# rstd's row through DRAM instead of diagonal products, and gate rows turned by transposes in a hybrid decoder layer

## The diff under test

A row of 1024 floats in DRAM is added. ScalarE's queue stores rstd (128x8, token on the partition) into it, element by element, and loads it back to all partitions. `rstd_rows`, the diagonal product on VectorE and two copies on ScalarE are removed. The gate rows (`gx`) are turned by eight transposes into both banks of `pCV`, and VectorE sums the four pieces with one reduction. The table of ones that summed them is gone from `gc`.

```diff
-GD_RAW, GD_LOGS, GD_WEIGHTS, GD_ROWS, GD_MAXIMA, N_GD = 3, 7, 22, 24, 28, 34
+GD_RAW, GD_LOGS, GD_WEIGHTS, GD_ROWS, GD_MAXIMA, N_GD = 4, 8, 23, 25, 29, 35
...
-            def rstd_rows():
-
-                pe.wait_ge(l_cst, 16)
-                pe.wait_ge(s_dg, 1)
-                for h, bank in enumerate((pT, pC)):
-                    pe.wait_ge(s_vs, 4 + h)
-                    mm(bank[:, :], ones, dg[:, 4 * h:4 * h + 4, :].rearrange("p b t -> p (b t)"), start=True, stop=True)\
-                        .then_inc(s_rp, 1)
...
             def gate_columns():
 
                 pe.wait_ge(s_gx, 2)
-                pe.wait_ge(l_gc, 16)
+                pe.wait_ge(l_cst, 16)
                 for b in range(NB):
-                    last = mm(pV[:, NG * b:NG * (b + 1)], gx[:, b * P:(b + 1) * P], gc[:, G_SUM:G_SUM + NG], start=True, stop=True)
+                    last = tp(pCV[:, b * P:(b + 1) * P], gx[:, b * P:(b + 1) * P], ident)
                 last.then_inc(s_gt, 1)
...
                 if b == 0 and q == 0:
-                    pe.wait_ge(s_gx, 2)
+                    pe.wait_ge(s_gd, GD_RAW)
...
             phase(1, None, {
-                3: [lambda: rstd_rows()],
                 16: [lambda: gate_rows()],
...
+            with nc.allow_non_contiguous_dma("rstd by block and token"):
+                act.dma_start(io["rstd"].rearrange("(b t) -> t b", t=P), rstd).then_inc(l_rd, 16)
             for b in range(NB):
                 values(b)
-            for h, bank in enumerate((pT, pC)):
-                act.wait_ge(s_rp, h + 1)
-                af(rstd_row[:, half(h)], bank[:, :], ACT.Copy).then_inc(s_rr, 1)
+                if b == 3:
+                    act.wait_ge(l_rd, 16)
+                    act.dma_start(rstd_row[:, :], io["rstd"].unsqueeze(0).broadcast_to([P, S])).then_inc(l_rr, 16)
             main_hi(*range(KD + 2, KD + 5))
...
-            v.tensor_tensor(dg[:, :, :], bc1(ident, NB), bc(rstd, P), ALU.mult).then_inc(s_dg, 1)
...
-                dve.wait_ge(s_rr, h + 1)
+                dve.wait_ge(l_rr, 16)
                 v.tensor_tensor(zx[c % 3][:, half(h)], pA[h][:, :], rstd_row[:, half(h)], ALU.mult).then_inc(s_zx, 1)
...
-                z = pV[:, 0:NG * NB].rearrange("p (b c) -> p c b", c=NG)
+                z = pCV[:, :].rearrange("p (b s c) -> p c b s", s=4, c=2 * NG)[:, 0:NG, :, :]
                 gate(stt(qk_g[:, :], gc[:, G_Q:G_Q + FOX_D], FOX_D ** -0.5, gc[:, G_K:G_K + FOX_D], ALU.mult, ALU.mult))
-                gate(v.tensor_tensor(gz[:, :, :], z, bc1(rstd, NG), ALU.mult))
+                gate(v.tensor_reduce(gz[:, :, :], z, AX_X, ALU.add))
+                gate(v.tensor_tensor(gz[:, :, :], gz[:, :, :], bc1(rstd, NG), ALU.mult))
                 gate(v.tensor_tensor(gz[:, :, :], gz[:, :, :], bc(gc[:, G_BIAS:G_BIAS + NG], NB), ALU.add))
...
+    io["rstd"] = nc.dram_tensor("rstd_by_token", [S], F32, kind="Internal").ap()
```

More of the change, by code:

```diff
@@ L104 @@
 G_Q, G_K = 96, 160
-G_SUM = 224
-N_GC = G_SUM + NG
+N_GC = 224
 RD, RA = 12, 14
 MD = 8
-GD_RAW, GD_LOGS, GD_WEIGHTS, GD_ROWS, GD_MAXIMA, N_GD = 3, 7, 22, 24, 28, 34
+GD_RAW, GD_LOGS, GD_WEIGHTS, GD_ROWS, GD_MAXIMA, N_GD = 4, 8, 23, 25, 29, 35
 def bc(ap, n):
@@ L233, in hybrid @@
         gx = at("gx", [P, S], F32, RB + 4224)
-        dg = at("dg", [P, NB, P], F32, RB + 8 * KB + 256)
         kn = [at(f"kn{i}", [P, FOX_H * FOX_D], F32, RB + 2112 * i) for i in range(2)]
@@ L349, in hybrid @@
         s_ou, s_os, s_tu = sem("own_unit_done"), sem("own_chunk_used"), sem("tail_unit_done")
-        s_rp, s_g, s_rgp = sem("rstd_spread"), sem("gate_rows_done"), sem("rg_gates_done")
+        s_g, s_rgp = sem("gate_rows_done"), sem("rg_gates_done")
         s_gt, s_gs, s_gb = sem("gate_rows_transposed"), sem("gate_sums_done"), sem("ml_max_spread")
@@ L358, in hybrid @@
         s_mh, s_lh = sem("weights_hi"), sem("late_weights_hi")
-        s_xh, s_xs, s_row, s_rr = sem("x_hi"), sem("x_squared"), sem("rstd_ready"), sem("rstd_row_saved")
+        s_xh, s_xs, s_row = sem("x_hi"), sem("x_squared"), sem("rstd_ready")
         s_kr, s_pe, s_ga, s_gc = sem("k_rms"), sem("param_act"), sem("gate_act"), sem("gate_cols_saved")
@@ L371, in hybrid @@
         s_msp, s_lsp, s_lsd = sem("weights_split"), sem("late_weights_split"), sem("late_weights_split_dve")
-        s_xl, s_cl, s_dg = sem("x_lo"), sem("stat_steps"), sem("rstd_diag")
+        s_xl, s_cl = sem("x_lo"), sem("stat_steps")
+        l_rd, l_rr = sem("rstd_stored"), sem("rstd_row_loaded")
         s_pd, s_init, s_mi = sem("param_dve"), sem("cleared"), sem("maxima_cleared")
@@ L644, in gate_rows @@
                 pe.wait_ge(s_wg, 2)
-                pe.wait_ge(s_rr, 2)
                 pe.wait_ge(s_vs, 6)
@@ L1822 @@
                     np.ones((P, P))], axis=1).astype(f32)
-    parts = np.where((i[:, None] % (2 * NG)) == np.arange(NG)[None, :], 1.0, 0.0).astype(f32)
     xs, ps = np.asarray(x)[0], np.asarray(p)[0, 0]
@@ L1839 @@
                                      np.asarray(fox_k_g)[0]]).astype(f32), (P, 1))
-        gc = np.concatenate([gc, parts], axis=1)
         arrays = {"xT": put(xc.T), "x": put(xc.reshape(NB, P, D)), "gc": put(gc), "pT": put(ps[c * P:n].T),
```

## What the kernel has to compute

```python
def rmsnorm(x, g):
    y = x32 * lax.rsqrt(jnp.mean(x32 * x32, axis=-1, keepdims=True) + EPS)
    return (y * g.astype(jnp.float32)).astype(x.dtype)
...
        u = rmsnorm(h, norm_g[l])
        z = jnp.einsum('bsd,de->bse', u, w_in[l])
        (rg_x, rg_gate, fq, fk, fv, ff, f_gate,
         mq, mk, mv, mi, mf, mo, m_gate) = jnp.split(z, splits, axis=-1)
        y_rg = rglru(rg_x, ...) * jax.nn.silu(rg_gate)
        y_fox = forgetting_attention(fq, fk, fv, ff, ...) * jax.nn.silu(f_gate)
        y_ml = mlstm(mq, mk, mv, mi, mf, mo, ...) * jax.nn.silu(m_gate)
        y = jnp.concatenate([y_rg, y_fox, y_ml], axis=-1)
        h = h + jnp.einsum('bse,ed->bsd', y, w_out[l])
        gate = jax.nn.sigmoid(jnp.einsum('bsd,de->bse', rmsnorm(h, ple_norm_g[l]), w_ple_gate[l]))
        h = h + gate * jnp.einsum('bsp,pd->bsd', p[l], w_ple[l])
```

## Baseline

| what | before |
|---|---|
| time, median of 2 runs | 369.54 us (369.35 to 369.73) |
| profiled execution, its own time | 368.01 us |
| span of its slowest core (all 8: 363.6 to 366.1) | 366.1 us |
| TensorE busy | 358.3 us (98%) |
| VectorE busy | 201.9 us (55%) |
| ScalarE busy | 192.1 us (52%) |
| GpSimd busy | 89.8 us (25%) |
| granted TensorE clock | 0.999 |
| DMA | 45.55 MB, mean 124 GB/s |

### One profiled run, no edit

One profiled execution on the slowest core, in us unless ns is written; L12 is line 12 of the kernel. 1 busy time (PEld: TensorE's weight loads), 2 busy tenths in 40 slices (PEclk: granted clock), 3 DMA queues, 4 the chain that ended last, 5 costly groups with the idle time before them and its releaser, 6 DMA issues. The chain is left out here.

```text
span 366.1 us, 4822 instructions; the slowest of 8 cores (363.6 to 366.1 us)
## 1 busy us (share of the span) xinstructions
PE 358.3 (98%) x1761; PEld 279.9 (76%) x1761; DVE 201.9 (55%) x383; ACT 192.1 (52%) x343; POOL 89.8 (25%) x91
## 2 busy tenths in 40 slices
PE   8999999999999999999989999999999999999995
PEld 4888877578777877877778888888888866667884
DVE  3743345668968905852553012432115779877876
ACT  4666753477539237548611013312417588767775
POOL 0000085822000152000007300176384000213520
PEclk9999999999999999999999999999999999999999
DMA  7999973321021121100900003733251998565961
GB/s 178 327 326 279 316 238 113 115 54 35 28 59 32 55 87 59 57 3 0 229 2 1 0 2 81 213 88 86 81 136 30 242 298 206 101 187 152 242 182 57
DMA packets 24390, 45.55 MB, mean 124 GB/s; under 512 B 2864, under 2 KB 3760, under 8 KB 24368
## 3 DMA queue, kind: packets, MB, share of 16 engines
q1 hardware_dynamic: 23664, 44.57, 43.3%
q10 hardware_dynamic: 704, 0.69, 0.7%
HBM read 44.65 MB, written 0.52 MB: 123 GB/s over the span
## 5 line engine op out<-in xcount | busy, mean ns | idle before, releaser
L502 PE MATMUL pA<-main_h,xh 128*128 128x512 f32 x188 | 78.1, 415 | 1.3 <-DVE main_l L1327 1.3
L504 PE MATMUL pA<-main_h,xl 128*128 128x512 f32 x188 | 73.6, 392 | 0.0
L503 PE MATMUL pA<-main_l,xh 128*128 128x512 f32 x188 | 73.4, 390 | 0.0
L488 POOL CAST own_h<-own_raw 128x512 fp32r<-128x512 f32 x40 | 27.6, 690 | 183.0 <-DMA own_raw<-in_w_own 130.4
L1327 DVE TENSOR_TENSOR main_l<-main_raw,main_h 128x512 fp32r<-128x512 f32 x82 | 55.1, 708 | 22.1 <-ACT main_h L964 21.9
L964 ACT ACTIVATE main_h<-main_raw 128x512 fp32r<-128x512 f32 x82 | 47.3, 623 | 12.5 <-DMA main_raw<-in_w_all 12.3
L490 POOL TENSOR_TENSOR own_l<-own_raw,own_h 128x512 fp32r<-128x512 f32 x40 | 52.9, 1322 | 3.2
L502 PEld LDWEIGHTS pA<-main_h,xh 128*128 128x128 f32 x188 | 35.3, 188 | 9.2 <-DVE main_l L1327 2.5
L504 PEld LDWEIGHTS pA<-main_h,xl 128*128 128x128 f32 x188 | 35.3, 188 | 7.8
L503 PEld LDWEIGHTS pA<-main_l,xh 128*128 128x128 f32 x188 | 35.4, 188 | 6.7 <-issue 0.7
L502 PE MATMUL pA<-xh,main_h 128*128 128x512 f32 x64 | 27.5, 429 | 0.0
(11 more groups left out here) (357 smaller groups left out, 714.8 us busy)
## 6 DMA issues: line engine op xcount, KB each, us to landing
main_raw<-in_w_all SPq DMA_DIRECT2D x40, 256.0 KB, 5.4
own_raw<-in_w_own SPq DMA_DIRECT2D x36, 256.0 KB, 2.8
main_raw<-in_w_out SPq DMA_DIRECT2D x24, 256.0 KB, 5.5
xraw<-in_xT SPq DMA_DIRECT2D x16, 256.0 KB, 7.7
xn<-in_x SPq DMA_DIRECT2D x8, 512.0 KB, 8.8
main_raw<-in_w_own SPq DMA_DIRECT2D x12, 256.0 KB, 6.1
late_raw<-in_w_gate SPq DMA_DIRECT2D x10, 256.0 KB, 6.2
main_raw<-in_w_gate SPq DMA_DIRECT2D x6, 256.0 KB, 10.2
```

The lines of the kernel that those rows point to most:

```text
L488: g.tensor_copy(own_h[i][:, :], own_raw[i][:, :]).then_inc(s_oh, 1)
L502: mm(bank, st_h, mv_h, start=first, stop=False)
L503: mm(bank, st_h, mv_l, start=False, stop=False)
L504: return mm(bank, st_l, mv_h, start=False, stop=last)
```

## Measured

The edit cost 4.2% of the run time.

The changed kernel takes 385.73 us (median of 11 runs, 381.85 to 403.96), the kernel before 369.44 us (10 runs). It is slower: the ratio is 1.0416, with a 95% interval of 1.0376 to 1.0457.

The account below looks back on a forecast made before the run. The prediction took TensorE as the bound: 369.5 us less 2.6 us leaving its stream gave 366.9, and 0.3 us of the gain returning as waits for weight pieces made it 367.2 us, range 365.8 to 369.3.

Parts of the forecast that it names:

- What bounds the stage: Where the change acts, TensorE was taken as the bound: busy 10.00 of 10.00 us from 76 to 86 us.
- What leaves TensorE's stream: Diagonal products and cheaper gate columns were to take 2.6 us out of TensorE's work, giving 366.9 us.
- the diagonal products: Products on TensorE, around step 3 of phase 1, that made rstd's row; removing them was to save 1.72 us.
- the gate columns: Products on TensorE costing 1.80 us, replaced by eight transposes at about 0.9 us; claimed saving 0.9 us.
- the 0.3 us taken off for later waits: Part of the gain expected to return as later waits for weight pieces: 0.3 us.
- The way through DRAM: Rstd's row stored from near 46.5 us and loaded back; its first reader stood at 60.8 us; no wait expected.
- The strongest way to the other side: Scattered writes drain slowly, ScalarE waits and delays values and weight pieces; TensorE stands 6 us: 373 us; slower by over 2%: 0.03.

## Looking back

### Why the prediction was wrong

The main cause of the 15.4 us is the store of rstd: 1,024 single elements of 4 bytes, side by side in 4 KB of DRAM, which hold up the DMA engines for the weight loads too. Added alone to the kernel before, with nobody waiting for it, this store made the kernel 13.5 us slower (383.7 us, ratio 1.037). Made in 128 runs of 32 bytes instead, with all the rest of the change in place, it let the changed kernel come out 0.7% faster than the kernel before (368.4 us, ratio 0.9934, 0.9904 to 0.9964). That kernel leaves the row's tokens in another order, so its outputs aren't the reference's; it shows what the single elements cost, and is no kernel to use.

**What bounds the stage.** The prediction took TensorE as the bound, busy all the time there. That was right, and the reason why any late weight piece costs at once: TensorE had no slack except what lay in the rings of pieces.

**What leaves TensorE's stream.** It counted 1.72 us for the diagonal products and 0.9 us for the gate columns, 2.6 in all. The trace after shows both: no gap is left at the former place, and the columns cost 0.88 us instead of 1.80. With the store in runs the time came out 2.4 us lower (1.3 to 3.6). Whether the 0.3 us taken off for later waits were right can't be told inside that interval. With the gate part alone no gain could be measured (ratio 1.000, 0.9974 to 1.0027), which neither confirms nor denies its 0.9 us.

**The way through DRAM.** The step that failed is the one that let the store start near 46.5 us, took the row to be needed some ten us after 60.8, and concluded "so I expect no wait". It gave neither transfer a duration. The store landed after 18.5 us and the load after another 11.7, so the row was there at 77.8 us, six after the 71.7 at which the third RG unit had begun before. Worse, the step asked only who waits for the row. The store shares its DMA engines with all weight loads, and from 52 to 66 us those engines moved 0.29 MB where they had moved 1.60 in the kernel before. The pieces of a core's own weights landed after some 15 us instead of 3, and TensorE stood 9.6 us for one of them.

**The strongest way to the other side.** It named the right object, 1,024 four-byte writes draining slowly, but the wrong path: ScalarE, waiting for them, holding up its own work. With ScalarE's wait moved behind that work the kernel took 386.5 us, no better, and with nobody waiting for the store at all 383.7 us. It gave 373 us, 13 too few, and the chance of 0.03 for slower by over 2% was too small for a transfer of which no row of the profile had a like.

**The sum, after the fact**, on the core shown, by starts of matmuls: phase 1 begins 0.33 us later (51.68 instead of 51.35); TensorE stands 9.76 us for the own piece (72.33 - 62.34 - 0.23); at the lower clock to 75.9 us it loses about 1.7 (starts 0.43 us apart instead of 0.23); it stands 3.85 us at the second place (91.05 - 86.97 - 0.23), where ScalarE is late with a sigmoid because the row landed at 77.8 us; and it loses about 2.6 at the lower clock to 96.3 us. That is 18.2; less the 2.6 us saved, 15.6, against 15.4 us of longer span. The second stand and its clock, 6.4 us, are the part that needs someone to wait for the row: with the store added alone TensorE has no such second stand. That run lacks this part, and it lacks the gain of 2.6 us too; its stand for the own piece was longer instead, 7.8 to 14.4 us over the 8 cores against 6.9 to 9.6, so its 13.5 us aren't a part of the 15.4 that could be subtracted.

The Trainium skill's page "DMA: Bandwidth & Descriptors", section "Rules for kernel authors", says that a strided last dimension becomes one descriptor per element and advises to make it contiguous. The traces agree: from 46 to 66 us ScalarE's queue has 1,040 packets in the changed kernel, and 288 with the store in runs, though the load of the row is then among them. That many packets need not be slow, however: 1,024 elements 256 bytes apart cost the kernel nothing (370.0 us, ratio 0.9999).

The same page, section "Back-pressure in remote DMA", says of writes between cores that "Stalled writes stall the source SDMA engine's other queues too." The writes here go to DRAM and not to another core, so it is a likeness and no proof. What the trace shows is such a picture: SyncE's loads, on another queue, moved 0.27 MB in 14 us while the store on ScalarE's queue was under way, and 1.59 MB in the kernel before.

What stays open is why the density counts. It isn't the number alone: 512 elements 4 bytes apart cost 11.8 us, nearly as much as 1,024 (13.5). It isn't only that different partitions write side by side: 8 bytes apart, the order with each partition's elements together was the slower one (377.5 us against 373.0). That small writes to the same few bytes of DRAM are taken one after the other would fit the order of the losses by distance, but was only argued, and it explains neither the losses of the two orders at 8 bytes nor that of half the elements. Whether one core alone, without seven others doing the same, would suffer as much wasn't tried.

### What to carry to other kernels

Before adding a transfer beside a loaded DMA stream, ask not only who waits for it but what it does to the loads that share its engines; a 4 KB store cost 13.5 us with nobody waiting for it. Store to DRAM in contiguous runs of each partition (32 bytes were enough here); where the order matters it has to be turned before the store, which wasn't tried. Where single elements can't be avoided, spread them: 256 bytes apart they cost nothing here, though the load back of such a row wasn't tried. Judge whether the loads flow by their bytes and landing times, not by the DMA engines' busy share. A count of what leaves a busy engine's stream can be right in the trace and still be worth nothing if a new kind of transfer has no row in the profile to cost it by: give that case a real chance in the range.

### What the runs showed of the hardware

- A store of 1,024 four-byte elements side by side took 15.5 to 26.9 us to land. With it under way a core's 16 DMA engines moved 21 GB/s over 14 us where they moved 114 in the kernel before (18 to 42 against 106 to 137 over the 8 cores). The same 4 KB in runs of 32 bytes landed after 6.1 us, behind the same loads.
- The loss falls with the distance of the elements, and little with their number: 13.5 us at 4 bytes, 7.8 and 3.8 at 8 bytes, none at 256; half the elements at 4 bytes still cost 11.8. All 8 cores made the store at about the same time.
- While the loads were held up, their packets filled 22.0% of the DMA engines' time on the slowest core of the changed kernel (0.27 MB), and 112.5% on that of the kernel with the store alone (0.70 MB).
- After standing 9.6 us and after standing 3.7 us, TensorE was granted half its clock for some 3.6 and 5.2 us of work (starts 0.43 us apart instead of 0.23), which cost about 4.3 us on top of the 13.6 us of standing.
